# A decoder layer on eight cores: value matmuls one step later, rotary work spread, tables issued later

## What was changed

Five edits: the table load of rotary number r is issued five tiles after the unit r-2, instead of two, in the opening stage; in the heads it is issued one step later. The value matmuls of step n-1 are issued in step n, and the copy of their result and the product by the reciprocal move with them. VectorE's rotary work (product with the sine, sum, block sums) is put in three successive steps instead of one, but for the last unit of a head. For the second key tile of a slot's own block, the first 130 query columns, all masked, are no longer computed: the score matmul and the exp take 128 columns, and VectorE clears the rest before the exp.

```diff
--- before.py
+++ after.py
@@ -422,7 +422,7 @@
             if n == 10:
                 sp_stage(('w', 1, 1))
             for r in range(2, 12):
-                if ROPE_PRO[r - 2] + 2 == n:
+                if ROPE_PRO[r - 2] + 5 == n:
                     sp_cs(0, r)
         sp.wait_ge(s_xn, NT)
         for t_, d_ in [(esel, esel_d)]:
@@ -446,7 +446,7 @@
             for k in range(NM):
                 if MOBA[a]:
                     for r in range(2, 12):
-                        if rope_end[r - 2] == k:
+                        if rope_end[r - 2] + 1 == k:
                             sp_cs(a, r)
                 if p == MEM_A - 1 and k in (1, 4, 8, 24):
                     sp_stage({1: ('s', 0, 0), 4: ('s', 1, 0), 8: ('n', 0, 0), 24: ('n', 1, 0)}[k])
@@ -454,9 +454,9 @@
                     sp_stage(('m', 2 * (p - MEM_A) + (k == 6), 0))
                 if p + 2 < NH and k in (28 if p == MEM_A - 1 else 12, 32, 35):
                     sp_stage(('w', p + 2, {32: 0, 35: 2}[k] if k >= 32 else 1))
-                if k in (5, 13, 25):
-                    sp_mix(4 * p + (5, 13, 25).index(k))
-                if k == 2 and p:
+                if k in (7, 15, 27):
+                    sp_mix(4 * p + (7, 15, 27).index(k))
+                if k == 3 and p:
                     sp_mix(4 * p - 1)
                 if k == 38 and a + 1 < NH and MOBA[a + 1]:
                     sp_cs(a + 1, 0)
@@ -751,7 +751,9 @@
             pe.wait_ge(s_mT, 3 * (MI[p] + 1))
             pe.wait_ge(s_const2, 64 if p < 12 else 80)
         for t in range(2):
-            ins = pe.matmul(ps[:, b + t, 0:SQ], lhsT=kT[p % 2][:, (2 * blk + t) * 128:(2 * blk + t) * 128 + 128], rhs=qT[p % 2][:, SQ * s:SQ * (s + 1)], start=True, stop=not masked)
+
+            c0 = 130 if blk == 4 * s and t else 0
+            ins = pe.matmul(ps[:, b + t, c0:SQ], lhsT=kT[p % 2][:, (2 * blk + t) * 128:(2 * blk + t) * 128 + 128], rhs=qT[p % 2][:, SQ * s + c0:SQ * (s + 1)], start=True, stop=not masked)
             if masked:
                 ins = pe.matmul(ps[:, b + t, 0:SQ], lhsT=esel[:, blk * 128:blk * 128 + 128], rhs=maskT[p % 2][:, SQ * s:SQ * (s + 1)], start=False, stop=True)
         ins.then_inc(s_S, 1)
@@ -845,7 +847,9 @@
                         pe_piece(p + 1, kind, i, half, pr)
                 if n >= 2 and (n - 2) % NM in ENDS:
                     pe_denom(4 * ((n - 2) // NM) + ENDS.index((n - 2) % NM))
-                pe_pv(n)
+                if n:
+                    pe_pv(n - 1)
+        pe_pv(NM * NH - 1)
         pe_denom(63)
 
     def pe_q2(cg, h):
@@ -1049,14 +1053,25 @@
         if n >= 3:
             act.wait_ge(s_pv, n - 2)
             act.wait_ge(s_da, n - 2)
-        if MOBA[p]:
+        c0 = 130 if blk == 4 * s else 0
+        if MOBA[p] and c0:
+            act.activation(out=Pb[n % 3][:, 0, :], in_=ps[:, b, 0:SQ], func=AF.Exp, scale=SCALE)
+            act.activation(out=Pb[n % 3][:, 1, c0:SQ], in_=ps[:, b + 1, c0:SQ], func=AF.Exp, scale=SCALE).then_inc(s_P, 1)
+        elif MOBA[p]:
             act.activation(out=Pb[n % 3][:], in_=ps[:, b:b + 2, 0:SQ], func=AF.Exp, scale=SCALE).then_inc(s_P, 1)
         else:
             if i == 0:
                 act.wait_ge(s_fb, 5 * (FI[p] + 1))
             k = 32 * s + 2 * blk
             act.activation(out=Pb[n % 3][:, 0, :], in_=ps[:, b, 0:SQ], func=AF.Exp, scale=SCALE, bias=fb[p % 2][:, k:k + 1])
-            act.activation(out=Pb[n % 3][:, 1, :], in_=ps[:, b + 1, 0:SQ], func=AF.Exp, scale=SCALE, bias=fb[p % 2][:, k + 1:k + 2]).then_inc(s_P, 1)
+            act.activation(out=Pb[n % 3][:, 1, c0:SQ], in_=ps[:, b + 1, c0:SQ], func=AF.Exp, scale=SCALE, bias=fb[p % 2][:, k + 1:k + 2]).then_inc(s_P, 1)
+
+    def act_osb(e):
+
+        act.wait_ge(s_pv, NM * (e // 4) + ENDS[e % 4] + 1)
+        if e:
+            act.wait_ge(s_mix, e)
+        act.activation(out=osb[:], in_=ps[:, 6, 0:SQ], func=AF.Copy).then_inc(s_osb, 1)
 
     def act_recip(e):
 
@@ -1130,12 +1145,9 @@
                     act.activation(out=flat(memn[:, 8 * i:8 * i + 8, :]), in_=stage[:], func=AF.Square).then_inc(s_msq, 1)
                 if n >= 2 and (n - 2) % NM in ENDS:
                     act_recip(4 * ((n - 2) // NM) + ENDS.index((n - 2) % NM))
-                if k in ENDS:
-                    e = 4 * p + ENDS.index(k)
-                    act.wait_ge(s_pv, n + 1)
-                    if e:
-                        act.wait_ge(s_mix, e)
-                    act.activation(out=osb[:], in_=ps[:, 6, 0:SQ], func=AF.Copy).then_inc(s_osb, 1)
+                if n and (n - 1) % NM in ENDS:
+                    act_osb(4 * ((n - 1) // NM) + ENDS.index((n - 1) % NM))
+        act_osb(63)
         act_recip(63)
 
     def act_ws(u, dst):
@@ -1246,6 +1258,11 @@
 
 
     def dve_rope(p, r):
+        dve_rot(p, r)
+        dve_ropesum(p, r)
+        dve_ksum(p, r)
+
+    def dve_rot(p, r):
         R, n = RN(p, r), rope_n(r)
         kind, idx = ROPE[r]
         i = UNO[(p, kind, idx)]
@@ -1253,14 +1270,24 @@
         dve.wait_ge(s_perm, R + 1)
         dve.wait_ge(s_cs[R % 2], 16 * (R // 2 + 1))
         dve.tensor_tensor(out=c[:, n:2 * n], in0=ps[:, BANK[i], 0:n], in1=c[:, n:2 * n], op=ALU.mult).then_inc(s_rot, 1)
+
+    def rope_dst(p, r):
+        kind, idx = ROPE[r]
+        return kT[p % 2][:, 512 * idx:512 * idx + 512] if kind == 'K' else qT[p % 2][:, SQ * idx:SQ * (idx + 1)]
+
+    def dve_ropesum(p, r):
+        R, n = RN(p, r), rope_n(r)
+        c = cs[R % 2]
         dve.wait_ge(s_cos, R + 1)
         dve.wait_ge(s_rot, R + 1)
-        dst = kT[p % 2][:, 512 * idx:512 * idx + 512] if kind == 'K' else qT[p % 2][:, SQ * idx:SQ * (idx + 1)]
-        dve.tensor_tensor(out=dst, in0=c[:, 0:n], in1=c[:, n:2 * n], op=ALU.add).then_inc(s_rope, 1)
+        dve.tensor_tensor(out=rope_dst(p, r), in0=c[:, 0:n], in1=c[:, n:2 * n], op=ALU.add).then_inc(s_rope, 1)
+
+    def dve_ksum(p, r):
+        kind, idx = ROPE[r]
         if kind == 'K':
-            dve.wait_ge(s_rope, R + 1)
+            dve.wait_ge(s_rope, RN(p, r) + 1)
             with nc.allow_low_precision("block sums feed a bf16 matmul"):
-                dve.tensor_reduce(out=ksumb[:, 2 * idx:2 * idx + 2], in_=dst.rearrange("p (b k) -> p b k", k=256), axis=AX.X, op=ALU.add).then_inc(s_ksumb, 1)
+                dve.tensor_reduce(out=ksumb[:, 2 * idx:2 * idx + 2], in_=rope_dst(p, r).rearrange("p (b k) -> p b k", k=256), axis=AX.X, op=ALU.add).then_inc(s_ksumb, 1)
 
     def dve_choose(p):
         m = MI[p]
@@ -1299,9 +1326,13 @@
         P = Pb[n % 3]
         if not _nfix(i):
             return
+        if blk == 4 * s:
+            if n >= 3:
+                dve.wait_ge(s_pv, n - 2)
+                dve.wait_ge(s_da, n - 2)
+            dve.memset(P[:, 1, 0:130], 0.0)
         dve.wait_ge(s_P, n + 1)
         if blk == 4 * s:
-            dve.memset(P[:, 1, 0:130], 0.0)
             dve.tensor_tensor(out=P[:, 0, 0:130], in0=P[:, 0, 0:130], in1=triext[:], op=ALU.mult)
             dve.tensor_tensor(out=P[:, 1, 130:SQ], in0=P[:, 1, 130:SQ], in1=triext[:, 2:130], op=ALU.mult).then_inc(s_fix, 1)
         elif blk == 4 * s + 3:
@@ -1386,6 +1417,8 @@
                 dve_maskT(0, 1)
 
     def dve_heads():
+
+        rope_at = {pr: k for k, items in STEPS[1].items() for kind, i, half, pr in items if pr is not None}
         dve_fix(0)
         for p in range(NH):
             for k in range(NM):
@@ -1397,9 +1430,17 @@
                     a = p + 1
                     if k == 3 and not MOBA[a]:
                         dve_fb(a)
+                    for r in range(11):
+                        if MOBA[a] and rope_at[r] + 2 == k:
+                            dve_ksum(a, r)
+                    for r in range(11):
+                        if MOBA[a] and rope_at[r] + 1 == k:
+                            dve_ropesum(a, r)
                     for kind, i, half, pr in STEPS[a].get(k, []):
-                        if pr is not None:
+                        if pr == 11:
                             dve_rope(a, pr)
+                        elif pr is not None:
+                            dve_rot(a, pr)
                         if kind == 'G':
                             dve_choose(a)
                         elif kind == 'T':
@@ -1411,8 +1452,8 @@
                     for kc in range(8):
                         ins = dve.scalar_tensor_tensor(out=memn[:, 8 * i + kc, :], in0=stage[:, 256 * kc:256 * kc + 256], scalar=gain(G_MEM, 8 * i + kc), in1=mrs[:], op0=ALU.mult, op1=ALU.mult)
                     ins.then_inc(s_memn, 1)
-                if n >= 2 and (n - 2) % NM in ENDS:
-                    dve_slot(4 * ((n - 2) // NM) + ENDS.index((n - 2) % NM))
+                if n >= 3 and (n - 3) % NM in ENDS:
+                    dve_slot(4 * ((n - 3) // NM) + ENDS.index((n - 3) % NM))
         dve_slot(63)
 
     def dve_q2(cg, h):
```

## The computation

```python
xn = rmsnorm(h, attn_norm_g[l])
proj = xn @ w_in[l]
qa, ka, va, qf, kf, vf, zf = jnp.split(proj, splits, axis=-1)
qa = rope(split_heads(qa, N_MOBA_HEADS), pos)
ka = rope(split_heads(ka, N_MOBA_HEADS), pos)
o_moba = moba_attention(qa, ka, va)      # top 3 past blocks of 256 keys + own block, causal
o_fox = forgetting_attention(...)        # s = q.k*SCALE + c_q - c_k, causal softmax
mixed = jnp.concatenate([merge_heads(o_moba), merge_heads(o_fox)], axis=-1)
h = h + mixed @ w_o[l]

def rope(x, pos):
    ...
    out = jnp.concatenate([x1 * cos - x2 * sin, x2 * cos + x1 * sin], axis=-1)
```

## Where the time went without the edit

| what | value |
|---|---|
| time, median of 3 runs | 2859.1 us (2847.94 to 3032.79) |
| the profiled execution: time / span of its slowest core | 2855.53 us / 2854.5 us |
| spans of the eight cores | 2839.9 to 2854.5 us |
| busy: TensorE / its weight loads / VectorE / ScalarE / GpSimd | 93% / 70% / 50% / 42% / 20% |
| opening stage | 0 to about 247 us |
| sixteen heads | about 247 to 1680 us |
| TensorE idle before value matmuls (L776), whole span / 310 to 1600 us | 47.1 us / 28.8 us |
| TensorE idle before the sums of squares (L795) | 90.4 us |

### Profiler output for the unedited kernel

One profiled execution on the slowest core, in us unless ns is written; L12 is line 12 of the kernel. 1 busy time (PEld: TensorE's weight loads), 2 busy tenths in 40 slices (PEclk: granted clock), 3 DMA queues, 4 the chain that ended last, 5 costly groups with the idle time before them and its releaser, 6 DMA issues.

```text
span 2854.5 us, 65460 instructions; the slowest of 8 cores (2839.9 to 2854.5 us)
## 1 busy us (share of the span) xinstructions
PE 2666.9 (93%) x24340; PEld 1986.0 (70%) x24340; DVE 1439.6 (50%) x2784; ACT 1213.1 (42%) x2103; POOL 568.9 (20%) x357
## 2 busy tenths in 40 slices
PE   4668999999999999999999989989999999999996
PEld 3556777777777777777777756568888888854442
DVE  5775656534444434446556541257776777730004
ACT  3442343445555555554344444444444444432121
POOL 1112211100011100012112127561111111123222
PEclk9778999999999999999999999999999999999998
DMA  8663222212122110123222184336444444445544
GB/s 239 187 181 101 83 92 85 73 48 78 63 79 78 49 63 20 48 80 102 89 89 86 51 291 156 124 117 224 164 148 148 149 149 149 148 157 192 192 180 148
DMA packets 82119, 349.79 MB, mean 123 GB/s; under 512 B 9744, under 2 KB 26384, under 8 KB 55184
## 3 DMA queue, kind: packets, MB, share of 16 engines
q1 hardware_dynamic: 81808, 345.60, 35.6%
HBM read 324.76 MB, written 20.81 MB: 121 GB/s over the span
## 4 chain that ended last, share of the span: by engine, by line
PE 87%; DVE 4%; DMA 3%; issue 2%; ACT 2%; SPq 1%; POOL 1%; DVEq 0%; ACTq 0%; POOLq 0%
PE ps L971 22%; PE ps L648 20%; PE ps L657 15%; PE ps L987 9%; PE ps L776 5%; PE ps L754 4%; PE ps L898 4%; PE ps L756 2%; DMA sb_xt<-xr 2%; DVE sb_dacc L1337 1%; PE ps L783 1%; PE ps L996 1%; DMA sb_xt<-xo 1%; PE ps L878 1%; DVE sb_h L1504 1%
## 5 line engine op out<-in xcount | busy, mean ns | idle before, releaser
L1337 DVE TENSOR_TENSOR sb_dacc<-sb_P,sb_dacc 128x516 f32<-128x516 bf16 x576 | 436.0, 757 | 277.1 <-ACT sb_P L1059 189.7
L648 PE MATMUL ps<-sb_xnT,sb_wk 128*128 128x512 bf16 x2048 | 505.4, 389 | 3.0 <-DVE sb_xnT L1357 3.0
L657 PE MATMUL ps<-sb_wv,sb_xnT 128*128 128x128 bf16 x8192 | 505.7, 219 | 0.2 <-ACT sb_V L1034 0.2
L657 PEld LDWEIGHTS ps<-sb_wv,sb_xnT 128*128 128x128 bf16 x8192 | 481.5, 98 | 13.8 <-issue 1.7
L648 PEld LDWEIGHTS ps<-sb_xnT,sb_wk 128*128 128x128 bf16 x2048 | 203.3, 100 | 204.3 <-issue 24.6
L1053 ACT ACTIVATE sb_P<-ps 128x516 bf16<-128x516 f32 x320 | 191.4, 600 | 248.6 <-PE ps L756 209.3
L1207 ACT ACTIVATE sb_y<-sb_t,sb_convb,sb_convw 128x512 f32<-128x512 f32 x176 | 143.6, 816 | 360.0 <-DVE sb_t L1473 359.9
L776 PE MATMUL ps<-sb_P,sb_V 128*128 128x258 bf16 (+1 forms) x1280 | 245.2, 273 | 47.1 <-DVE sb_P L1306 21.4
L754 PE MATMUL ps<-sb_q,sb_kT 128*128 128x258 bf16 x1280 | 280.2, 275 | 1.1 <-DVE sb_m L1294 1.0
L987 PE MATMUL ps<-sb_aT,sb_wd 128*128 128x512 bf16 x1232 | 266.1, 379 | 0.0
L535 POOL TENSOR_TENSOR sb_cs<-sb_kbf,sb_cs 128x512 f32<-128x512 bf16 (+1 forms) x96 | 112.2, 1168 | 643.4 <-ACT sb_kbf L1026 643.4
(11 more groups left out here) (167 smaller groups left out, 3549.3 us busy)
## 6 DMA issues: line engine op xcount, KB each, us to landing
sb_ws<-wup SPq DMA_DIRECT2D x88, 1024.0 KB, 5.2
sb_stage<-wh SPq DMA_DIRECT2D x48, 1024.0 KB, 5.0
sb_ws<-wdn SPq DMA_DIRECT2D x64, 704.0 KB, 6.3
sb_cs<-csk SPq DMA_DIRECT2D x64, 512.0 KB, 3.3
sb_xt<-xr SPq DMA_DIRECT2D x28, 1024.0 KB, 8.3
sb_ws<-wo SPq DMA_DIRECT2D x16, 1024.0 KB, 6.0
sb_cs<-csq SPq DMA_DIRECT2D x32, 258.0 KB, 3.1
sb_hT<-xh SPq DMA_DIRECT2D x4, 2064.0 KB, 32.3
```

The source lines that it names most:

```text
L648: ins = pe.matmul(ps[:, BANK[i], 0:n], lhsT=w[:, kc, :], rhs=xnT[:, kc, c0:c0 + n], start=(kc == 0), stop=(kc == KC - 1))
L657: ins = pe.matmul(ps[:, BANK[i], 128 * t:128 * t + 128], lhsT=xnT[:, kc, c0:c0 + 128], rhs=wvv[:, kc, :], start=(kc == 0), stop=(kc == KC ...
L1337: dve.tensor_tensor(out=dacc[:], in0=P[:], in1=dacc[:], op=ALU.add).then_inc(s_da, 1)
```

## Expected

Bounds: TensorE in the heads, the loop of tile loads and normalisation in the opening stage. 34 + 3 + 15 = 52 us off the profiled 2855.5 gave about 2804, taken as 2807 us, range 2780 to 2842.

## Measured

Faster: a run takes 2.7% less time than it did.

The changed kernel took 2777.94 and 2777.65 us in two of its four executions. Against the kernel before on the same chips the ratio is 0.9733, with a 95% interval of 0.9688 to 0.9779: 2.7% faster, about 76 us. (In the other two, of 2996.6 and 3018.97 us, the four cores of one die ran at a lower clock, so the plain median of 2887.27 us says nothing of the change.)

A forecast was written before the change was run, and what follows sets the result against it.

The forecast's parts named there:

- TensorE waits in the heads for the value operand, and a step of slack takes the wait away: Sixteen heads: TensorE idles 47.1 us before value matmuls; issuing them a step later wins back about 34 us.
- some would come back: Whole kernel: some waits return elsewhere, so 2807 us was taken instead of about 2804.
- the new order asks nothing earlier of ScalarE: Heads: no earlier demand on ScalarE or VectorE; the exp still finds the buffer of three steps before free.
- the 34 of the sum: Heads: about 34 of the 47.1 us that TensorE idles before value matmuls were expected back.
- the sum for the heads (34 and 3): Heads: 34 us from waits before value matmuls plus 3 us from 64 shorter score matmuls.
- The opening stage: Tile loads and normalisation: table loads waiting for rotary results hold x tiles; issued three tiles later, they find buffers free; 15 us.
- 15 of VectorE's roughly 40 idle us: Opening stage, first to last tile load: VectorE becomes the floor; 15 us gained, as load and rotary permutation waits remain.
- the tables would come too late: Late tables hold up rotary work and VectorE: twelve waits of 4 us, about 2900 us; slower was given 0.05.
- Spreading the rotary work stops the vector queue from bunching: Heads: splitting VectorE's rotary work keeps its queue from bunching; no size of its own, named beside the 34 us.
- The half tile for 3 us: Heads: a 258-column score matmul of about 273 ns becomes 128 columns at about 219 ns, 64 times: 3 us.

## Afterwards

### Why the prediction was right in direction and too small in size

The kernel was to become 52 us faster by the sum and was put at 2807 us, between 2780 and 2842. It took 2777.9 us, 76 us less by the ratio and a little below the low end. A gain of over 2% had been given a chance of 0.40 and one within 2% a chance of 0.55; it was 2.7%.

The main cause of the gain is that the value matmuls were issued a step later: with this part alone the kernel took 0.9848 of the time before (0.9827 to 0.9868) and the sixteen heads 42.0 us less. The second cause is the later table loads of the opening stage: alone they gave 0.9906 (0.9873 to 0.9939) and an opening shorter by 26.3 us. Together that is 68.3 of the 72.0 us by which opening and heads became shorter. The remaining 3.7 us are about what the half tile is worth (3.2 us in the heads, done alone).

- **TensorE waits in the heads for the value operand, and a step of slack takes the wait away: right.** The idle time before value matmuls fell from 47.2 to 6.9 us. It was also right that some would come back, though the prediction first said that the new order asks nothing earlier of ScalarE: TensorE now gets to the next score matmul sooner and waits 10.1 us there (1.0 before), mostly for the exp, and with the deferral alone 5.3 us for the sums that the denominators are made of (1.2 before). So, with the deferral alone, all of TensorE's idle time in the heads fell by 26 us in the mean of the cores (49.7 to 23.5), not by the 34 of the sum.
- **The clock was left out of the sum: the term that was mis-sized.** The heads were counted as 34 us of waits, at an unchanged clock. But the waits lie close together at the heads' ends, where TensorE has little or no projection work to fill them: at one such place it was busy for 1.94 of 4 us, its granted clock fell to 0.5, that is 1.2 instead of 2.4 GHz, and it stayed there for 6.8 us. Eight 512-column matmuls took 3.62 us in that stretch and 1.89 us after it. With the value matmuls deferred and nothing else changed, the time at half clock in the heads fell from 35.8 to 3.4 us, and TensorE was busy 15.4 us less with the same 14240 matmuls. With the 26.2 us of idle time this makes 41.6 us; the medians over the cores give 42.0. The term of 34 us for the waits was too large by 8 and the missing clock was worth 15, so the two errors cancel in part: that the sum for the heads (34 and 3) came as near as it did to the 46.1 us measured is in part luck. A run that left the value matmuls in place and only let VectorE mask before it sums confirms the tie: idle time before value matmuls down by 18.3 us, half-clock time down by 27.3 us, heads shorter by 24.9 us. The Trainium skill states the same dependence ("TensorE: Matmul & The Clock Gate", section "What's actually happening": the throttled state is the default, and activity releases it, with two levels of 1.2 and 2.4 GHz); by that rule fewer waits mean more time at the upper level, and the traces here agree, with 35.8 us at half clock before and 3.4 after.
- **The opening stage: right mechanism, wrong size.** A table load in the one load queue waited for a rotary result and held the next x tile. Before, the load queue of core 1 stood 78.2 us in such waits ahead of the last tile load (78.2 to 82.2 us on the eight cores), and in none after. The prediction counted on 15 of VectorE's roughly 40 idle us; with the later table loads alone 26.3 came. It reserved too much for loads and other waits that would remain: VectorE's busy share of 100 to 200 us rose from 73% to 90% (91% with the whole change). That the tables would come too late, the way to a slower kernel, did not happen.
- **Spreading the rotary work stops the vector queue from bunching: wrong.** Done alone it gave 1.0001 (0.9988 to 1.0013), with 45.6 us idle before value matmuls (47.2 before). At a slot's end the sum of the probabilities and the sum of its halves stand before the masking, not the rotary work. No run shows a gain from it.
- **The half tile for 3 us: fits, but not shown by a time.** The score matmul of 128 columns took 218 ns against 274 ns. With the half tile alone the heads were 3.2 us shorter, within the spread of the cores; no ratio of times is on record for it.

### What to carry to other kernels

When a mostly busy TensorE has short waits close together, read the granted clock there in windows of a few us: in this kernel such a cluster cost its own length and often again some us at half clock, so that removing the waits was worth more than their sum (42 us for 26 us of idle time). Before spreading or shortening a queue's work, follow the chain of waits at the places where the waits occur: work that comes in a bunch somewhere in the stage (here the rotary part) need not stand in front of the one that is waited for. In a single load queue that works in order, a load whose buffer is not free holds all loads behind it; try issuing it later (here three tiles later, for 26 us).

### What was not expected of the hardware

- In the kernel before, at the end of one head on core 1, the granted clock fell at 722.8 us, 1.7 us into a wait of TensorE of 2.75 us, with TensorE busy for 1.94 of the 4.8 us before. At the end of another, on the same core, it fell at 1159.7 us, and the longest single wait there was 1.7 us. At the first it was still at the lower level in 4.00 of 4 us of full work, at a granted clock of 0.55. The windows of the second (TensorE busy first, granted clock third from the end):

```profile
1156.00:1160.00 4.00, 1.33 (x9) 0.58 (x8) 2.88 (x3) 2.54 (x7) 1.89 (x1) 0.96 0.00 0
1160.00:1164.00 4.00, 2.87 (x10) 1.33 (x11) 1.91 (x6) 1.72 (x5) 0.00 (x0) 0.50 0.01 2
```

- At the first of these places VectorE's sum of the two halves of an SBUF tile (L1343) took 1.86 us where its median is 0.43 us, and 1.77 us of it stand in the chain as "issue". GpSimd's cast of a weight tile (L523) ran from 720.86 us for 2.08 us, over the same stretch. The rows of the timeline:

```profile
721.37 1.86 DVE L1343 TENSOR_TENSOR sb_dh<-sb_dacc 128x258 f32<-128x258 f32 x1 [0.17 <-DVE sb_dacc L1337]
720.86 2.08 POOL L523 CAST sb_wv<-sb_stage 128x2048 bf16<-128x2048 f32 x1 [6.37 <-DMA sb_stage<-wh]
```

The traces of the eight cores of the kernel before bear this out. That sum ran 512 times, and 63 of them took 1.1 us or more; every one of the 63 met a GpSimd instruction (eight more did and stayed fast), and the 441 that met none took at most 0.43 us. The sum of the probabilities (L1337), also with two SBUF inputs, took up to 2.4 us when it met one and at most 0.70 us when it did not. The Trainium skill ("GPSIMD Engine Reference", section "1. Specifications") lists GpSimd's SBUF interface as shared with VectorE, with contention for VectorE instructions of two SBUF inputs, and the traces agree. By an estimate from the lengths of the slow sums inside TensorE's waits, they make up to 7 to 13 us, by core, of the 47 us that TensorE idled before value matmuls; most of the wait stands without them. No run changed GpSimd's work, so what moving its casts would give was not tested.
